# One step of a hybrid encoder on eight cores: the first prefix tile's products taken chunk by chunk during the start

## The chip, the cores and the metric

The kernel runs on the eight cores of one Trainium2 chip, as one program without exchange between cores. The metric is the device time in microseconds of the slowest core; 462.62 us is the median of three runs before the change (462.45 to 463.2).

## The reference

One layer of an encoder is applied to a prompt of 1024 tokens and to 8 sample streams of 16 tokens, with D_MODEL 1024:

```python
ada = silu(c) @ w_ada + b_ada                  # six sections: shift, scale, gain, twice
h = rmsnorm(x, g_pre_mix) * (1.0 + sc1) + sh1
q, f, i, g, bg, cg, xv = split(h @ w_in)
...
logf = logaddexp(log(lb), log1p(-lb) + log_sigmoid(f)); k = (1 - lb) * sigmoid(-f)
o, S = recurrence over tokens: S = exp(logf) * S + outer(k, i); o = q @ S
x = x + gt1 * rmsnorm(merge(o, short conv) @ w_o, g_post_mix)
h = rmsnorm(x, g_pre_ffn) * (1.0 + sc2) + sh2
x = x + gt2 * rmsnorm((silu(conv3(h @ w_gate)) * (h @ w_val)) @ w_down, g_post_ffn)
```

## The kernel before

Each core owns 128 prompt tokens, with 4 halo tokens ahead of them, and one sample stream of 16: T = 148 columns, held as X and M with the 1024 features in KD = 8 chunks of 128 partitions. The state of the recurrence before its own tokens it works out for itself, from PRE = 7 prefix tiles of 128 earlier tokens (`x_prefix`, four buffers): for each tile only the columns f and i of the input projection are needed, then logf, then a rank-128 update of the state.

**Start.** SyncE issues all DMAs in the order of `LOADS`, through seven slots of 1 MB (`raw`): for slot n it waits until what lay there is used up (`hold`). "ada" units 0 to 7 hold w_ada for the first shift and scale, one chunk of 128 features each; "main" units 0 to 3 hold the f and i columns, two feature chunks each. For each chunk a TensorE does `first_ada(a)` (the row of scale and shift), VectorE copies the row out, TensorE turns it into columns (`first_columns(a)`), VectorE finishes scale1 and shift1 (`first_modulation`, L711 to L720) and applies them to the own tokens (`own_h`, L725 and L728), and TensorE multiplies chunk a with the f and i weights for the own tokens (`own_f_i`, L1112). Row sums of squares for the norms come from TensorE with a matrix of ones (`mean_square`, L1140), ScalarE turns them into 1/rms (`rstd_of`).

**Prefix tiles.** Their f product must be close to exact float32, so operands are split into a high half in a fast format and the rest: `high_part` (ScalarE, L264) and `low_part` (GpSimd for units 0 to 2, VectorE for unit 3; L277) for the weights, `high_prefix` (ScalarE) and `low_prefix` (GpSimd, L381) for the tile. `prefix_product` (L1158) makes three passes over 8 chunks, 24 matmuls of 512 columns, once for f (part 0, signal `zf_mm`) and once for i (part 1, `zi_mm`). The loop over j runs on three engines at once: VectorE normalizes and modulates tile j+1 (`norm`, L767 and L769), ScalarE splits it, then `softplus` on tile j's f (L483 to L485), VectorE goes on to logf (L805 to L820), ScalarE copies i out (L516) and squares tile j+3's x (L428; squares(j + 4), for the own tokens are number 0), and GpSimd adds the 8 chunks of squares up (L397, three instructions). TensorE's order in pass j is written out: f product, mean_square(j + 3), suffix(j - 1) (needs logf), state(j - 2), i product, and two units of the second round of w_ada (`ada`, L1078).

**After the tiles** TensorE takes the remaining products n = 4 to 67 in order (`product`, L1216), with short work of the recurrence between them. Lower bounds of the forget gate are needed as columns (`lb_cols`) and as rows over all partitions (`lb_rows`, L687 to L707).

## Time and profile before

| what | before |
|---|---|
| median of three runs | 462.62 us |
| the profiled execution, its own time: slowest core, first to last instruction | 471.1 us (core 7) |
| same execution, core 0 | 463.7 us |
| TensorE busy, core 7 | 434.1 us (92%) |
| VectorE, ScalarE, GpSimd busy | 199.5, 134.5, 54.1 us |
| first product of the prefix tiles starts, core 7 | 67.49 us |
| product 4 starts, core 7 | 166.18 us |
| product 4 starts, core 0 | 164.87 us |

The profile gives, for one core, each instruction's start and length; a matmul of float32 operands is counted as two instructions. "Granted clock" is the share of TensorE's full clock of 2.4 GHz that it was given: 0.50 is 1.2 GHz. Idle time is put down to what ended it.

### The profile page before, as it was taken

How to read it: one execution, taken by the hardware profiler on the slowest of the kernel's cores; microseconds unless marked ns; L12 is line 12 of the kernel's file. 1: busy time of each engine (PE TensorE's matmuls, PEld its weight loads, DVE VectorE, ACT ScalarE, POOL GpSimd, SP SyncE). 2: the span in 40 equal slices, each digit the busy share in tenths (PEclk: the TensorE clock that was granted, in tenths of full speed). 3: DMA queues.
4: the chain of work that ended last, by engine and by line, in shares of the span. 5: the costliest groups of instructions: out<-in, count | busy, mean ns of one | idle time of the engine just before them, and what ended most of it. 6: DMA issues, size and time to landing. Idle time of an engine off the chain costs nothing.

```text
span 471.1 us, 7325 instructions; the slowest of 8 cores (462.6 to 471.1 us)
## 1 busy us (share of the span) xinstructions
PE 434.1 (92%) x3024; PEld 396.0 (84%) x3024; DVE 199.5 (42%) x439; ACT 134.5 (29%) x273; POOL 54.1 (11%) x41
## 2 busy tenths in 40 slices
PE   0579799999999999999999999969999999999993
PEld 0458596876788899999999997749999999999992
DVE  2756865769676625574512330072132232210002
ACT  1420436354653535303443401231110110111111
POOL 1141433543332000000000000020000000000000
PEclk9959798999999999899999899998899999899998
DMA  7997939398240025635654466999977766667201
GB/s 215 335 342 237 330 144 293 129 301 303 86 156 0 0 90 186 248 115 181 246 191 177 181 237 222 314 330 336 352 242 247 266 232 232 231 213 250 101 1 51
DMA packets 15296, 98.25 MB, mean 209 GB/s; under 512 B 1952, under 2 KB 2080, under 8 KB 4512
## 3 DMA queue, kind: packets, MB, share of 16 engines
q1 hardware_dynamic: 15264, 97.79, 61.0%
q8 instruction: 24, 0.39, 0.3%
q14 instruction: 8, 0.07, 0.1%
HBM read 96.60 MB, written 1.18 MB: 208 GB/s over the span
## 4 chain that ended last, share of the span: by engine, by line
PE 87%; DVE 8%; issue 2%; DMA 1%; ACT 1%; SPq 0%; ACTq 0%; DVEq 0%
PE p_products L1216 54%; PE p_products L1158 17%; PE p_products L1112 3%; PE p L1078 3%; DMA sb_param_cols<-cols 1%; PE p L1182 1%; PE p L1294 1%; DVE sb_modulations L720 1%; PE p L1140 1%; PE p L1101 1%; PE p L1091 1%; PE p L1301 1%; PE p L1348 1%; DVE sb_lb_rows L691 1%; PE p L1174 1%
## 5 line engine op out<-in xcount | busy, mean ns | idle before, releaser
L1216 PE MATMUL p_products<-sb_middle,sb_raw_weights 128*128 128x148 f32 x1280 | 174.8, 301 | 2.6 <-DVE sb_middle L970 2.6
L1216 PEld LDWEIGHTS p_products<-sb_middle,sb_raw_weights 128*128 128x128 f32 x1280 | 172.3, 200 | 3.0 <-DVE sb_middle L970 2.8
L1158 PE MATMUL p_products<-sb_weight_halves,sb_h_prefix_halves 128*128 128x512 f32 x336 | 81.5, 400 | 0.0
L1158 PEld LDWEIGHTS p_products<-sb_weight_halves,sb_h_prefix_halves 128*128 128x128 f32 x336 | 63.4, 192 | 16.6 <-issue 3.7
L1216 PE MATMUL p_products<-sb_hidden,sb_raw_weights 128*128 128x148 f32 x352 | 46.6, 296 | 0.0
L1216 PEld LDWEIGHTS p_products<-sb_hidden,sb_raw_weights 128*128 128x128 f32 x352 | 46.2, 196 | 0.0
L1038 DVE TENSOR_SCALAR sb_gate_conv<-sb_gate_with_history,sb_param_cols 128x148 f32<-128x148 f32 x22 | 5.5, 295 | 48.5 <-ACT sb_gate_with_history L652 48.5
L652 ACT ACTIVATE sb_gate_with_history<-p_products 128x296 f32<-128x296 f32 x11 | 4.6, 418 | 67.6 <-PE p_products L1216 67.6
L1112 PEld LDWEIGHTS p_products<-sb_middle,sb_raw_weights 128*128 128x128 f32 x128 | 21.1, 234 | 3.0 <-issue 2.2
L1112 PE MATMUL p_products<-sb_middle,sb_raw_weights 128*128 128x148 f32 x128 | 22.7, 342 | 0.0
L1061 DVE TENSOR_TENSOR sb_middle<-sb_middle,sb_rstd 128x592 f32<-128x592 f32 x2 | 1.5, 772 | 49.7 <-ACT sb_middle L614 49.7
L1140 PE MATMUL p<-sb_squares,sb_constants 128*128 128x128 f32 (+1 forms) x58 | 9.7, 317 | 13.4 <-ACT sb_squares L428 13.4
L1140 PEld LDWEIGHTS p<-sb_squares,sb_constants 128*128 128x128 f32 x58 | 9.1, 223 | 13.9 <-issue 13.6
L397 POOL TENSOR_TENSOR sb_squares<-sb_squares 128x512 f32<-128x512 f32 (+2 forms) x15 | 16.7, 1113 | 28.5 <-ACT sb_squares L428 27.7
L1216 PEld LDWEIGHTS p_products<-sb_merged,sb_raw_weights 128*128 128x128 f32 x128 | 16.5, 192 | 3.8 <-issue 2.5
L1216 PE MATMUL p_products<-sb_merged,sb_raw_weights 128*128 128x148 f32 x128 | 17.4, 294 | 1.1 <-DVE sb_merged L1024 1.1
L381 POOL TENSOR_TENSOR sb_h_prefix_halves<-sb_x_prefix,sb_h_prefix_halves 128x1024 fp32r<-128x1024 f32 x6 | 14.4, 2406 | 24.6 <-ACT sb_h_prefix_halves L446 24.6
L769 DVE TENSOR_SCALAR sb_x_prefix<-sb_x_prefix,sb_modulations 128x128 f32<-128x128 f32 x48 | 17.1, 427 | 0.2
L1078 PE MATMUL p<-sb_raw_weights,sb_silu_c 128*32 128x512 f32 x128 | 16.1, 624 | 0.0
L285 POOL TENSOR_TENSOR sb_middle<-sb_middle,sb_rstd 128x296 f32<-128x296 f32 x1 | 0.8, 819 | 130.6 <-ACT sb_rstd L586 130.6
L277 POOL TENSOR_TENSOR sb_weight_halves<-sb_raw_weights,sb_weight_halves 128x2048 fp32r<-128x2048 f32 x3 | 13.6, 4530 | 18.5 <-ACT sb_weight_halves L264 18.5
L1101 PEld LDWEIGHTS p<-sb_constants,sb_ada_rows 128*128 128x128 f32 x32 | 4.6, 207 | 13.1 <-DVE sb_ada_rows L714 13.1
(226 smaller groups left out, 483.9 us busy)
## 6 DMA issues: line engine op xcount, KB each, us to landing
sb_raw_weights<-w_main SPq DMA_DIRECT2D x52, 1024.0 KB, 6.4
sb_raw_weights<-w_ada SPq DMA_DIRECT2D x24, 1024.0 KB, 11.1
sb_raw_weights<-w_down SPq DMA_DIRECT2D x8, 1024.0 KB, 6.1
sb_x_prefix<-x_prefix SPq DMA_DIRECT2D x7, 512.0 KB, 11.8
sb_raw_weights<-w_down SPq DMA_DIRECT2D x4, 768.0 KB, 5.0
sb_x_own<-x_own SPq DMA_DIRECT2D x1, 592.0 KB, 6.0
y<-sb_middle SPq DMA_DIRECT2D x2, 296.0 KB, 2.2
sb_constants<-const SPq DMA_DIRECT2D x1, 442.0 KB, 7.5
```

The lines of the kernel that those rows point to most:

```text
L277: eng.tensor_tensor(halves[:, m, 1], unit(m), f32(halves[:, m, 0]), ALU.subtract).then_inc(sem(low_name(m)), 1)
L381: pool.tensor_tensor(hp[:, j % 2, 1], xp[:, j % X_SLOTS], f32(hp[:, j % 2, 0]), ALU.subtract) \
L397: last = pool.tensor_tensor(sq[:, 0:half, 0:P], sq[:, 0:half, 0:P], sq[:, half:2 * half, 0:P], ALU.add)
L691: link(dve.reciprocal(a, e))
L769: last = dve.tensor_scalar(x[:, k], x[:, k], scale1[:, k, 0:1], shift1[:, k, 0:1], ALU.mult, ALU.add)
L1038: last = dve.tensor_scalar(y[:, a], u, ffn_w[:, w, f:f + 1], None, ALU.mult)
L1078: last = pe.matmul(p6[COND * j:COND * (j + 1), :], silu_c[:, k, :], raw[:, n % RAW_SLOTS, j * 512:(j + 1) * 512], start=(k == 0), stop=(k ...
L1101: last = pe.matmul(p7[:, 2 * half:2 * half + 2], ada_rows[:, half * P:(half + 1) * P], group_rows, start=True, stop=True)
L1112: last = pe.matmul(pz[:, m // 2, m % 2 * T:(m % 2 + 1) * T], unit(a // 2)[:, at:at + P], M[:, a, :], start=opens, stop=opens, skip_group_c ...
L1140: last = pe.matmul(p4[:, 0:n], ones, sq[:, k, 0:n], start=(k == 0), stop=(k == KD - 1 or q >= 3))
L1158: last = pe.matmul(pz[:, bank, :], hp[:, j % 2, a, k, :], halves[:, k // 2, b, at:at + HW], start=(q == 0 and k == 0), stop=(q == 2 and k ...
L1216: last = pe.matmul(pz[:, bank, i * T:(i + 1) * T], unit(m)[:, at:at + P], moving[:, k0 + k, :], start=start, stop=stop, skip_group_check=n ...
```

## The change

Five things change in the stretch before and within the prefix tiles.

1. The f and i weights arrive in halves of 512 KB, one feature chunk each, in a new order (`half_load`, `SECOND_HALF_AFTER`), cols ahead of x_own; the masks of the recurrence (the larger part of `const`) arrive later; the lower-bound rows are no longer loaded.
2. `first_prefix(k)`: tile 0's six matmuls of chunk k (three passes, f and i) are done between the steps of the start, as soon as both halves of chunk k of weights and of the tile are there; pass 0 of the tile loop keeps no product. Accumulators move to other banks.
3. The lower-bound rows are made by TensorE: VectorE writes the column values on diagonals, TensorE multiplies with ones (`lower_bound_rows`), ScalarE copies.
4. The squares of the first three tensors are added up over the chunks before `mean_square` too (VectorE for 0 and 1, GpSimd for 2), which is then one product instead of eight.
5. All low halves are made by VectorE (`low_part`, `first_low`, `low_prefix`), in single chunks; GpSimd keeps only sums of squares. In exchange ScalarE applies scale and shift (`own_h`, `modulate`), in single chunks. The second round of w_ada is taken 0, 2, 3, 3 units a pass instead of 2, 2, 2, 2.

```diff
-ADA_AFTER, ROUND_AT = (2, 2, 2, 2, 0, 0, 0), {4: 1}
+ADA_AFTER, ROUND_AT = (0, 2, 3, 3, 0, 0, 0), {4: 1}
...
-LOADS = [("ada", 0), ("ada", 1), ("main", 0), ("ada", 2), ("ada", 3), ("main", 1), ("ada", 4), ("ada", 5), ("main", 2),
+LOADS = [("ada", 0), ("main", 0), ("ada", 1), ("ada", 2), ("main", 1), ("ada", 3), ("ada", 4), ("main", 2), ("ada", 5),
          ("ada", 6), ("main", 3), ("ada", 7)] + \
     [("ada", a) for a in range(KD, 2 * KD)] + [("main", m) for m in range(SPLIT, U_O)]
...
-X_FIRST, X_AFTER = (2, 3), {KD + 1: 4, KD + 3: 5, KD + 5: 6}
+X_AFTER = {KD - 1: 2, KD: 3, KD + 2: 4, KD + 4: 5, KD + 6: 6}
...
+SECOND_HALF_AFTER = {("ada", 1): 1, ("ada", 3): 3, ("ada", 5): 5, ("ada", 7): 7}
+ZF_BANK = (3, 0, 3, 0, 3, 0, 3)
+ZI_BANK = (None, 1, 2, 1, 2, 1, 2)
...
+        def low_part(dve, c):
+
+            dve.wait_ge(sem(f"fi_in{c}"), 16)
+            dve.wait_ge(sem("w_hi"), c + 1)
+            dve.tensor_tensor(fi_chunk(halves[:, c // 2, 1], c), fi_chunk(unit(c // 2), c), f32(fi_chunk(halves[:, c // 2, 0], c)),
+                              ALU.subtract).then_inc(sem("w_lo"), 1)
...
+                def half_load(c):
+                    sp.dma_start(fi_chunk(unit(c // 2), c), fi_chunk(io["w_main"][c // 2], c)).then_inc(sem(f"fi_in{c}"), 16)
...
+                    if kind == "main" and u < SPLIT:
+                        half_load(2 * u)
+                        return
...
-                sp.dma_start(lb_rows[:, 0], io["lb_rows"]).then_inc(sem("lb_in"), 16)
+                sp.dma_start(const[:, 0:N_EARLY], io["const"][:, 0:N_EARLY]).then_inc(sem("const_in"), 16)
                 for n in range(len(LOADS)):
                     load(n)
...
-                    last = pool.tensor_tensor(hp[:, 0, 1, ks], xp[:, 0, ks], f32(hp[:, 0, 0, ks]), ALU.subtract)
-                last.then_inc(sem("hp_lo"), 1)
-                for j in range(PRE - 1):
-                    if j + 3 <= PRE:
-
-                        pool.wait_ge(sem("sq"), j + 4)
-                        for half in (4, 2, 1):
-                            last = pool.tensor_tensor(sq[:, 0:half, 0:P], sq[:, 0:half, 0:P], sq[:, half:2 * half, 0:P], ALU.add)
-                            if half > 1:
-                                link(last)
-                        last.then_inc(sem("sq_sum"), 1)
-                    low_prefix(j + 1)
...
+                def modulate(j, k):
+
+                    act.wait_ge(sem("norm"), j + 2)
+                    act.wait_ge(sem("mods"), k + 1)
+                    x = xp[:, j % X_SLOTS, k]
+                    act.activation(x, x, ACT.Identity, scale=scale1[:, k, 0:1], bias=shift1[:, k, 0:1]).then_inc(sem("x_h"), 1)
+
+                def first_high(k):
+
+                    modulate(0, k)
+                    act.wait_ge(sem("x_h"), k + 1)
+                    act.activation(hp[:, 0, 0, k], xp[:, 0, k], ACT.Copy).then_inc(sem("hp_first_hi"), 1)
...
+                def own_h(a):
+
+                    act.wait_ge(sem("mods"), a + 1)
+                    for tokens, c in ((SAMP, 1), (PROMPT, 0)):
+                        last = act.activation(M[:, a, tokens], M[:, a, tokens], ACT.Identity, scale=scale1[:, a, c:c + 1],
+                                              bias=shift1[:, a, c:c + 1])
+                    link(last)
+                    act.activation(M[:, a, HALO_T], M[:, a, HALO_T], ACT.Copy, scale=halo_mask).then_inc(sem("h_own"), 1)
...
+                own_h(3)
+                first_high(1)
+                high_part(act, 4)
+                own_h(4)
+                first_high(2)
                 squares(2)
-                act.wait_ge(sem("x_first_h"), KD)
-                act.activation(hp[:, 0, 0, 4:], xp[:, 0, 4:], ACT.Copy).then_inc(sem("hp_hi"), 1)
+                high_part(act, 5)
+                own_h(5)
+                first_high(3)
...
+                own_h(7)
+                first_high(6)
+                modulate(0, 7)
+                act.wait_ge(sem("x_h"), KD)
+                act.activation(hp[:, 0, 0, KD - 1], xp[:, 0, KD - 1], ACT.Copy).then_inc(sem("hp_hi"), 1)
...
+                for k in range(KD):
+                    modulate(1, k)
+                high_prefix(1)
+                own_copy()
...
-                    if j + 1 < PRE:
+                    if 0 < j < PRE - 1:
+                        for k in range(KD):
+                            modulate(j + 1, k)
                         high_prefix(j + 1)
...
+                link(dve.tensor_tensor(log_lb, log_lb, lbs[:, 3], ALU.add))
+                dve.wait_ge(sem("const_in"), 16)
...
+                def sum_of_squares(q):
+
+                    dve.wait_ge(sem("sq"), q + 1)
+                    n = P if q else T
+                    for half in (4, 2, 1):
+                        last = dve.tensor_tensor(sq[:, 0:half, 0:n], sq[:, 0:half, 0:n], sq[:, half:2 * half, 0:n], ALU.add)
+                        if half > 1:
+                            link(last)
+                    last.then_inc(sem("sq_sum"), 1)
...
+                def first_low(k):
+
+                    dve.wait_ge(sem("hp_first_hi" if k < KD - 1 else "hp_hi"), k + 1 if k < KD - 1 else 1)
+                    dve.tensor_tensor(hp[:, 0, 1, k], xp[:, 0, k], f32(hp[:, 0, 0, k]), ALU.subtract) \
+                        .then_inc(sem("hp_first_lo"), 1)
...
+                sum_of_squares(0)
                 dve.wait_ge(sem("rstd"), 1)
...
+                low_part(dve, 2)
+                norm(1)
+                first_modulation(3)
+                low_part(dve, 3)
+                first_low(0)
+                first_modulation(4)
+                first_low(1)
+                low_part(dve, 4)
+                first_modulation(5)
...
+                    if 0 < j < PRE - 1:
+                        low_prefix(j + 1)
...
-                    pe.wait_ge(sem("sq"), q + 1)
+                    pe.wait_ge(sem("sq_sum"), q + 1)
...
+                    pe.matmul(p4[:, 0:n], ones, sq[:, 0, 0:n], start=True, stop=True).then_inc(sem("ms_mm"), 1)
+
+                def lower_bound_rows():
+
+                    for n, bank in enumerate((pz[:, ZF_BANK[0], :], p5[:, :])):
+                        pe.wait_ge(sem("lb_diagonal"), n + 1)
+                        pe.matmul(bank, ones, pt[:, n], start=True, stop=True).then_inc(sem("lb_mm"), 1)
+
+                def first_prefix(k):
+
+                    pe.wait_ge(sem("hp_first_lo"), k + 1)
+                    pe.wait_ge(sem("w_lo"), k + 1)
+                    if k == 0:
+                        pe.wait_ge(sem("lb_rows"), 2)
+                    for part, bank, done in ((0, zf(0), "zf_mm"), (1, zi(0), "zi_mm")):
+                        at = (k % 2 * 2 + part) * HW
+                        for q, (a, b) in enumerate(PASSES):
+                            last = pe.matmul(bank, hp[:, 0, a, k, :], halves[:, k // 2, b, at:at + HW],
+                                             start=(q == 0 and k == 0), stop=(q == 2 and k == KD - 1))
+                        if k == KD - 1:
+                            last.then_inc(sem(done), 1)
...
+                first_ada(0)
                 mean_square(0)
-                pe.wait_ge(sem("silu_c"), 1)
-                for a in range(KD):
-                    first_ada(a)
-
-                    if a >= 2:
-                        own_f_i(a - 2)
-                    first_columns(a)
-                    if a == 3:
-                        mean_square(1)
-                own_f_i(KD - 2)
+                lower_bound_rows()
+                first_columns(0)
+                first_ada(1)
+                first_columns(1)
+                own_f_i(0)
+                first_ada(2)
+                first_columns(2)
+                mean_square(1)
+                own_f_i(1)
+                first_ada(3)
+                own_f_i(2)
+                first_columns(3)
+                first_prefix(0)
+                first_ada(4)
+                own_f_i(3)
+                first_columns(4)
+                first_prefix(1)
+                first_ada(5)
+                own_f_i(4)
+                first_columns(5)
+                first_prefix(2)
                 mean_square(2)
-                own_f_i(KD - 1)
+                first_ada(6)
+                own_f_i(5)
+                first_columns(6)
+                first_prefix(3)
+                first_ada(7)
+                own_f_i(6)
+                first_columns(7)
+                first_prefix(4)
+                first_prefix(5)
+                own_f_i(7)
+                first_prefix(6)
+                first_prefix(7)
...
                     if j >= 1:
-                        pe.wait_ge(sem("hp_lo"), j + 1)
-                    if j < 2:
-                        pe.wait_ge(sem(f"bank{j}"), 1)
-                    else:
-                        pe.wait_ge(sem("softplus_used"), j - 1)
-                        pe.wait_ge(sem("dve_z"), j - 1)
-                    prefix_product(j, 0, j % 2).then_inc(sem("zf_mm"), 1)
+                        pe.wait_ge(sem("hp_hi"), j + 1)
+                        if j == 1:
+                            pe.wait_ge(sem("bank0"), 1)
+                        else:
+                            pe.wait_ge(sem("softplus_used"), j - 1)
+                            pe.wait_ge(sem("dve_z"), j - 1)
+                        prefix_product(j, 0).then_inc(sem("zf_mm"), 1)
                     if j + 3 <= PRE:
                         mean_square(j + 3)
                     if j >= 1:
                         suffix(j - 1)
                     if j >= 2:
                         state(j - 2)
-                    if j < 2:
-                        pe.wait_ge(sem(f"bank{2 + j}"), 1)
-                    else:
-                        pe.wait_ge(sem("v_rows"), j - 1)
-                    prefix_product(j, 1, 2 + j % 2).then_inc(sem("zi_mm"), 1)
+                    if j >= 1:
+                        if j <= 2:
+                            pe.wait_ge(sem(f"bank{j}"), 1)
+                        else:
+                            pe.wait_ge(sem("v_rows"), j - 1)
+                        prefix_product(j, 1).then_inc(sem("zi_mm"), 1)
                     if j in ROUND_AT:
                         ada_columns(ROUND_AT[j])
...
```

## Rows read from the trace of the kernel before

**Rows 1.** Spans and mean granted clock of two cores
```profile
core 0: 463.7 us, clock 0.955
...
core 7: 471.1 us, clock 0.937
```

**Rows 2.** TensorE in time, core 7 (start, us, line, operation, out<-in, count, idle)
```profile
13.37 3.72 PE L1140 MATMUL p<-sb_squares,sb_constants 128*128 128x148 f32 x16 [13.37 <-ACT sb_squares L428]
...
28.58 1.94 PE L1091 MATMUL p<-sb_raw_weights,sb_silu_c 128*32 128x256 f32 x16
30.45 3.73 PE L1112 MATMUL p_products<-sb_middle,sb_raw_weights 128*128 128x148 f32 x16
...
40.71 1.07 PE L1091 MATMUL p<-sb_raw_weights,sb_silu_c 128*32 128x256 f32 x16
41.71 2.28 PE L1112 MATMUL p_products<-sb_middle,sb_raw_weights 128*128 128x148 f32 x16
43.83 0.50 PE L1101 MATMUL p<-sb_constants,sb_ada_rows 128*128 128x2 f32 x4
...
67.49 6.05 PE L1158 MATMUL p_products<-sb_weight_halves,sb_h_prefix_halves 128*128 128x512 f32 x24
...
87.81 0.38 PE L1140 MATMUL p<-sb_squares,sb_constants 128*128 128x128 f32 x2
```

**Rows 3.** The chain that ended last, core 7 (start, us, what)
```profile
94.15 1.85 PE p L1078 x16
...
166.18 4.03 PE p_products L1216 x32
...
259.61 0.86 PE p L1344 x2
```

**Rows 4.** Windows of core 7: PE busy, granted clock, DMA share, GB/s
```profile
23.00:33.00 10.00, 6.54 (x46) 0.51 0.99 337
...
57.00:61.00 4.00, 4.00 (x26) 0.57 1.01 383
```

**Rows 5.** VectorE in time, core 7
```profile
23.31 3.10 DVE L720 TENSOR_SCALAR sb_modulations<-sb_modulations,sb_param_cols 128x2 f32<-128x2 f32 x1
...
45.87 1.22 DVE L781 TENSOR_TENSOR sb_x_prefix<-sb_x_prefix,sb_rstd 128x1024 f32<-128x1024 f32 x1
47.12 1.37 DVE L732 TENSOR_SCALAR sb_x_prefix<-sb_x_prefix,sb_modulations 128x128 f32<-128x128 f32 x5
...
63.62 2.28 DVE L277 TENSOR_TENSOR sb_weight_halves<-sb_raw_weights,sb_weight_halves 128x2048 fp32r<-128x2048 f32 x1
...
82.77 2.32 DVE L767 TENSOR_TENSOR sb_x_prefix<-sb_x_prefix,sb_rstd 128x1024 f32<-128x1024 f32 x1
85.13 2.72 DVE L769 TENSOR_SCALAR sb_x_prefix<-sb_x_prefix,sb_modulations 128x128 f32<-128x128 f32 x8
```

**Rows 6.** ScalarE in time, core 7
```profile
17.85 0.19 ACT L457 ACTIVATE sb_lb_cols<-sb_lb_cols 128x4 f32<-128x4 f32 x1
17.95 0.19 ACT L458 ACTIVATE sb_lb_cols<-sb_lb_cols 128x4 f32<-128x4 f32 x1
...
19.80 1.91 ACT L264 ACTIVATE sb_weight_halves<-sb_raw_weights 128x2048 fp32r<-128x2048 f32 x1 [0.19 <-DMA sb_raw_weights<-w_main]
...
73.57 0.60 ACT L483 ACTIVATE sb_logf_steps<-p_products 128x512 f32<-128x512 f32 x1 [0.20 <-PE p_products L1158]
...
78.51 0.31 ACT L440 ACTIVATE sb_rstd<-sb_rstd 128x128 f32<-128x128 f32 x1
...
81.35 1.05 ACT L428 ACTIVATE sb_squares<-sb_x_prefix 128x1024 f32<-128x1024 f32 x1
```

**Rows 7.** GpSimd in time, core 7
```profile
21.86 4.53 POOL L277 TENSOR_TENSOR sb_weight_halves<-sb_raw_weights,sb_weight_halves 128x2048 fp32r<-128x2048 f32 x1 [11.84 <-ACT sb_weight_halves L264]
...
82.48 3.75 POOL L397 TENSOR_TENSOR sb_squares<-sb_squares 128x512 f32<-128x512 f32 x3 [6.64 <-ACT sb_squares L428]
```

**Rows 8.** DMA of core 7, 0 to 62 us in 40 slices of 1.55 us
```profile
GB/s 0 141 247 187 272 295 311 312 322 322 344 338 322 349 365 354 317 349 333 349 296 365 349 344 174 11 359 254 248 259 280 367 272 275 344 352 383 328 402 412
```

More of the change, by code:

```diff
@@ L104, with landings @@
     LOADS += [("main", _m)] + [("ada", a) for a in ADA_LATE.get(N_O + _m - U_O, ())]
-X_FIRST, X_AFTER = (2, 3), {KD + 1: 4, KD + 3: 5, KD + 5: 6}
+X_AFTER = {KD - 1: 2, KD: 3, KD + 2: 4, KD + 4: 5, KD + 6: 6}
 LOAD_OF = {unit: n for n, unit in enumerate(LOADS)}
+SECOND_HALF_AFTER = {("ada", 1): 1, ("ada", 3): 3, ("ada", 5): 5, ("ada", 7): 7}
+ZF_BANK = (3, 0, 3, 0, 3, 0, 3)
+ZI_BANK = (None, 1, 2, 1, 2, 1, 2)
+def landings(n):
+    return sum(1 for i in range(n % RAW_SLOTS, n + 1, RAW_SLOTS) if not (LOADS[i][0] == "main" and LOADS[i][1] < SPLIT))
 X1_ORDER = (0, 1, 3, 2)
@@ new lines, in _ @@
+                first_low(2)
+                low_part(dve, 5)
+                first_modulation(6)
+                first_low(3)
+                low_part(dve, 6)
+                norm(2)
+                first_modulation(7)
+                first_low(4)
+                low_part(dve, 7)
+                first_low(5)
+                first_low(6)
+                first_low(7)
+                dve.wait_ge(sem("hp_first_lo"), KD)
+                dve.sem_inc(sem("hp_lo"), 1)
+                low_prefix(1)
@@ L1156, in prefix_product @@
+                def prefix_product(j, part):
+                    for q, (a, b) in enumerate(PASSES):
+                        if q == 2 and part == 0:
+                            pe.wait_ge(sem("hp_lo"), j + 1)
                         for k in range(KD):
                             at = (k % 2 * 2 + part) * HW
[L1158 removed]
+                            last = pe.matmul(zi(j) if part else zf(j), hp[:, j % 2, a, k, :], halves[:, k // 2, b, at:at + HW],
```

240 lines of the change are left out of this document (110 added, 130 removed).

## The prediction, made before the changed kernel had run

> **What bounds the kernel now.** I read first the spans of the cores: 471.1 us on core 7, 463.7 on core 0 [rows 1]. The median of the runs shown is 462.62, some 8.5 below the profiled execution's own time. I make the sum on core 7, for the stretch up to product 4, which starts at 166.18 [rows 3]; core 0 starts it 1.3 us earlier (the table above), so most of what core 7 has more lies behind the change. The difference I find there I take off the median. From product 4 on TensorE takes the same work in the same order, 92% of the whole span it is busy, and nothing behind the loop is changed but one wait on masks that land 100 us early. So the time moves by as much as the start of product 4 does, one for one.
>
> Then TensorE in order of time [rows 2]. It has two stretches. From 67.49 on it is never idle up to product 4 on core 7; before 67.49 it works at eight steps of about 5 us and waits between them. What the reader is to see is the length of the same group at different times: `first_ada` takes 1.94 us at 28.58 and 1.07 at 40.71, `own_f_i` 3.73 at 30.45 and 2.28 at 41.71. The windows say why: from 23 to 33 the granted clock is 0.51, from 57 to 61 it is 0.57, that is, mostly 1.2 GHz [rows 4], each time after sparse work. VectorE shows a second cost: one operation on two columns, 0.23 us elsewhere, takes 3.10 us and ends at 26.41, just when GpSimd's low half of 4.53 us, begun at 21.86, ends at 26.39 [rows 5, 7]. It recurs with the two other low halves of GpSimd, partly on the path. The Trainium skill (SBUF — State Buffer, "SBUF: two separate sides") has VectorE and GpSimd share one pair of ports as a lock that is held for the whole instruction; by that rule the new loop would still have its wait at `norm`, where these rows show 2.32 against 1.22 us beside GpSimd's sums [rows 5, 7], and I keep 2.3 there.
>
> **When the data are there.** Summing the GB/s row over slices of 1.55 us, 4.58 MB have come at 18.0 us [rows 8]; that is what lies up to main unit 0, and ScalarE, which waited for it, starts at 19.80 [rows 6]. So a transfer lands 1.8 us after its bytes are through. In the new order ada 0 has 1.98 MB up to its end (10.1 + 1.8 = 11.9 us), ada 1 lands at 16.8, ada 2 at 23.0, ada 3 at 27.4, ada 7 at about 47.5, its half unit at 49. All are ahead of need from ada 4 on: slots are freed early enough. The x tile behind `hp_lo` 1 and the ada units queued behind it on SyncE issue near 62 us and are wanted from 85 on; were that cover gone, their 12 us of flight would stand on the path.
>
> **The start, step by step.** Per item, end to start [rows 2]: `first_ada` 1.0 (1.9 slow), `own_f_i` 2.1 (3.75 slow), `first_columns` 0.5. `first_prefix` is 6 of 24 matmuls in 5.7 us: 1.4. VectorE: three small operations 0.78, a low half of one chunk 1.22 (half of 2.28 and a bit), `first_low` 0.3, from 1.37 for five [rows 5].
> TensorE begins with ada 0 at 11.9, slow as its first work was before (16 instructions in 3.72 us). `first_ada(0)` 1.9, mean_square 0.5, two products of 512 columns: 0.86 each at full clock [rows 3], so 1.7 slow, both: 17.7. That is what lower-bound rows cost here, 3.9 us with the 0.5; they take the place of 3.72 us of mean_square, and of VectorE's own work on the rows. Columns, VectorE's small operations and its first low half bring chunk 1's columns to 21.2. `own_f_i(0)` slow 24.9; ada 2, columns and mean_square(1) 27.9; `own_f_i(1)`, half slow, 30.5; ada 3 31.5; `own_f_i(2)` 33.6; columns 34.2; then TensorE waits for VectorE: 0.8 + 1.2 + 0.3 gives 36.5, and `first_prefix(0)` ends at 37.9.
> Three steps follow (a = 4, 5, 6): 1.0 + 2.1 + 0.5, a wait of 1.15 for scale, shift and low half, and 1.4: 6.2 each, with a short mean_square 18.7 in all: 56.6. The last step: 1.0 + 2.1 + 0.5 + 1.15 + 1.4 + 0.1 + 1.4 + 2.1 + 1.4 + 1.4 = 12.6: 69.2. One more fall of the clock as from 57 to 61 costs 1.7: the start ends at 70.9, tile 0 done. Bounds: everything at full clock from `first_ada(1)` on and no fall, 66; three falls and a half, 77.
> ScalarE is not in the way: some 28 us of work between 5 and 60, and each `own_h` (about 0.9) ends before its product is next. VectorE has about 45 us of work from 8 to 65, the GpSimd stalls gone.
>
> **The loop.** Softplus of tile 0 starts with its f product, 0.7 before the end: S = 70.2, against 73.57 before [rows 6]. From there before and after have the same chain to the squares of tile 3: S + 7.8 to the squares (81.35), GpSimd 3.75 from 82.48 to 86.23 [rows 6, 7], so 12.7 us. Before, TensorE filled this with tile 0's i product, two ada units and tile 1's f product, and was ready at 87.81 [rows 2]. After, it has only tile 1's f product, 5.7 us, done at 76.6, for pass 0 has neither products nor ada units; mean_square(4) stands ahead of suffix(0) and the i product in its queue, and waits for the sums until 82.9. That is a new wait of 6.3 us, on the path. Then 78.4 us as before (87.81 to 166.18), and the two ada units moved behind it, 1.85 [rows 3]. After such idling the clock falls, as from 23 on; from rows: two ada steps' worth of slow work, 1.7 to 3 us at most, 0 at least; I take 1.8.
> Product 4: 70.2 + 12.7 + 78.4 + 1.85 + 1.8 = 164.95, against 166.18: 1.2 us earlier. 462.62 - 1.2 = 461.4.
> The other chain, ScalarE and VectorE, must keep up. Before, a pass took 15.2 us, of which scale and shift on VectorE 2.72 for eight [rows 5]. After, ScalarE does them, in series too: small operations there start 0.10 apart at 4 columns, one of 128 columns takes 0.31 [rows 6]; between 0.15 and 0.31 each, I take 0.23, 1.8 for eight. VectorE's low half, 1.22, goes partly into its 0.7 us wait for `lse`: +0.5. A pass is then 14.8 to 15.4, and with S it stays about 2.4 us ahead of TensorE to the end. The Trainium skill (VectorE: DVE Perf Modes, "The TRN2 errata") charges ScalarE a fixed 224 cycles for each operation from SBUF, 0.29 us at 128 columns by its 1.2 GHz; by that figure five passes lose 2.5 to 3 us, and the sum would come out some 0.5 later.
>
> **Rivals.** (a) The start runs faster: TensorE's dense `first_prefix` between light steps keeps the clock up. For it: of 6.2 us of a step 3.5 are dense products, in two groups. Against: it begins slow, and the wait ahead of `first_prefix(0)` is 2.3 us. The end of the start is then 66 to 68 and product 4 comes 4 to 6 us earlier: 457.5.
> (b) Slower: the clock. At 1.2 GHz one whole step (ada 0.9, own 1.6, prefix 1.4) costs 3.9 us more, and the 6.3 us wait stays. The break-even is a start that ends at 72.1; one slow step more than I count gives 74.8 and 465. For it: from 57 to 61 the clock was low though TensorE is counted busy throughout [rows 4], and the new steps have 1.15 us of waiting in each 6.2. The Trainium skill (TensorE: Matmul & The Clock Gate, Part 1) calls the throttled clock the default and full speed what activity releases.
> (c) No change: the tile taken out of the loop comes back whole as waiting. 12.3 us of products leave; 6.3 come back as the wait, the start grows by 3.4, and 1.8 + 1.85 by clock and ada. A start that ends at 71.5 to 73 gives this.
>
> **Chances and range.** Forecast, a gain of 1 to 3.5 us: 0.35. (a): 0.13. (c), within 0.2% (0.9 us), which is about what a measurement of this kernel can tell from no change: 0.21. (b): 0.31. Faster 0.48, same 0.21, slower 0.31. The forecast alone spans 459.1 to 461.7. The range must take in both ends of the start, 66 and near 76: -5 and +4.4: 457.3 to 467.
>
> **What the profile after would show.** No operation of VectorE over 2 us with a tiny tile before 60 us; the last L1112 and tile 0's last product at 68 to 73 us; TensorE idle for 5 to 7 us after tile 1's f product, ended by GpSimd's sum; a granted clock of 0.5 right behind it; product 4 at 163 to 167. Wrong would be: a start that ends before 66 or after 76, an order in which squares of tile 3 are ready earlier than 12.7 us after S, or ScalarE's eight operations above 0.35 us each, so that suffix waits for logf in each pass.

## The result, and the profile after

The change makes the kernel slower: 466.3 us (466.0 to 467.1, three executions) against 462.85 us (462.45 to 463.26, five), ratio 1.0079 with an interval of 1.0062 to 1.0096. The forecast was 461.4, a gain; the time lies in the stated range of 457.3 to 467, on the other side of no change. In some executions of every kernel, the one before too, some cores run at a granted clock of 0.94 or less and 7 to 75 us longer; all times and spans below leave these cores out, and where a run had many of them, it says how many executions or cores its numbers are from.

The spans of the cores in the profiled execution of the changed kernel, which took 466.32 us; before, cores 0 and 7 were shown in [rows 1].

```profile
core 0: 462.7 us, clock 0.975
...
core 5: 464.5 us, clock 0.971
core 6: 459.5 us, clock 0.976
core 7: 461.6 us, clock 0.980
```

TensorE of core 5, the slowest one, in order of time (start, us, engine, line, operation, out<-in, count, idle before). It answers to [rows 2]: L1178 is `first_ada`, L1199 `own_f_i`, L1241 `first_prefix`, L1253 `prefix_product`, L1224 `mean_square`, L1230 the lower-bound rows.

```profile
12.39 1.94 PE L1178 MATMUL p<-sb_raw_weights,sb_silu_c 128*32 128x256 f32 x16 [12.39 <-DMA sb_raw_weights<-w_ada]
...
14.91 1.92 PE L1230 MATMUL p_products<-sb_logf_steps,sb_constants 128*128 128x512 f32 x2
16.62 1.45 PE L1230 MATMUL p<-sb_logf_steps,sb_constants 128*128 128x512 f32 x2
...
31.11 1.93 PE L1178 MATMUL p<-sb_raw_weights,sb_silu_c 128*32 128x256 f32 x16 [2.11 <-DMA sb_raw_weights<-w_ada]
32.97 3.03 PE L1199 MATMUL p_products<-sb_middle,sb_raw_weights 128*128 128x148 f32 x16
...
38.49 0.97 PE L1241 MATMUL p_products<-sb_weight_halves,sb_h_prefix_halves 128*128 128x512 f32 x3 [2.16 <-DVE sb_h_prefix_halves L792]
...
40.09 1.07 PE L1178 MATMUL p<-sb_raw_weights,sb_silu_c 128*32 128x256 f32 x16
...
57.41 0.96 PE L1241 MATMUL p_products<-sb_weight_halves,sb_h_prefix_halves 128*128 128x512 f32 x3 [1.02 <-DVE sb_h_prefix_halves L792]
...
70.63 0.85 PE L1241 MATMUL p<-sb_weight_halves,sb_h_prefix_halves 128*128 128x512 f32 x3
...
71.45 5.74 PE L1253 MATMUL p_products<-sb_weight_halves,sb_h_prefix_halves 128*128 128x512 f32 x24
83.94 0.80 PE L1224 MATMUL p<-sb_squares,sb_constants 128*128 128x128 f32 x2 [6.75 <-POOL sb_squares L402]
...
85.39 7.38 PE L1253 MATMUL p_products<-sb_weight_halves,sb_h_prefix_halves 128*128 128x512 f32 x24
```

The window right behind the wait on core 5 (us, busy times, granted clock, DMA share, GB/s):

```profile
84.00:87.00 3.00, 3.00 (x8) 2.52 (x9) 0.00 (x0) 2.97 (x8) 0.00 (x0) 0.50 0.45 188
```

Four things are to be seen. Tile 0 is done at 71.3 (70.9 was forecast), and the steady steps wait 1.02 us for `first_low` (1.15 forecast). Tile 1's f product is followed by a wait of 6.75 us, on all eight cores, that GpSimd's sum of squares ends (6.3 forecast); behind it the granted clock is 0.50, and the next product takes 7.38 us instead of 5.74. But on core 5 `first_ada(3)` waits for its DMA until 31.11, where I had its data at 27.4, and it and the product behind it run slow once more.

Product 4 (L1311) starts at 164.3 to 168.2 us on the eight cores, 166.5 in the mean; in the kernel before, read from the same view of all eight cores, at 164.1 to 166.0, 165.0 in the mean. So the mean core reaches it 1.5 us later and the slowest 2.2 us later. Both differences are smaller than the 3.5 us between the medians. So by these two profiles the loss is not all ahead of product 4.

The chain that ended last on core 5 (start, us, what), of the pass that begins at 87.00, and its end.

```profile
87.00 0.59 ACT sb_logf_steps L536
...
92.90 1.23 DVE sb_h_prefix_halves L798
...
95.83 0.69 DVE sb_logf_halves L906
96.52 2.25 DVE sb_x_prefix L833
99.58 2.41 ACT sb_x_prefix L451 x6
102.04 0.94 issue
102.98 0.59 ACT sb_logf_steps L536
...
159.55 0.70 DVE sb_logf_halves L906
160.30 0.72 PE p L1266 x2
...
167.87 2.14 PE p_products L1311 x17
```

From softplus (L536) to softplus it is 15.98 us here and 15.7 to 16.0 in each of the five passes, on ScalarE and VectorE alone; 15.2 before, and 14.8 to 15.4 forecast. On all eight cores the chain between 100 and 150 us is these two engines'.

In the kernel before, this stretch was all TensorE on core 7. On its cores 0 to 3, whose granted clock was 0.955 to 0.965 where core 7's was 0.937, it was not: there the chain of the other engines ended last up to 100.8 us, and TensorE waited for it. Core 0 (L1140 is `mean_square`):

```profile
100.81 0.46 PE L1140 MATMUL p<-sb_squares,sb_constants 128*128 128x128 f32 x2 [1.00 <-POOL sb_squares L397]
```

Where the 0.8 us of the changed kernel's pass come from can be read in core 5's ScalarE and VectorE, to be held against [rows 5, 6].

```profile
65.19 0.48 ACT L451 ACTIVATE sb_x_prefix<-sb_x_prefix,sb_modulations 128x128 f32<-128x128 f32 x1
...
82.81 3.19 ACT L451 ACTIVATE sb_x_prefix<-sb_x_prefix,sb_modulations 128x128 f32<-128x128 f32 x8 [2.70 <-DVE sb_x_prefix L833]
...
98.79 3.19 ACT L451 ACTIVATE sb_x_prefix<-sb_x_prefix,sb_modulations 128x128 f32<-128x128 f32 x8 [3.01 <-DVE sb_x_prefix L833]
```

```profile
92.90 1.23 DVE L798 TENSOR_TENSOR sb_h_prefix_halves<-sb_x_prefix,sb_h_prefix_halves 128x1024 fp32r<-128x1024 f32 x1
...
96.44 2.32 DVE L833 TENSOR_TENSOR sb_x_prefix<-sb_x_prefix,sb_rstd 128x1024 f32<-128x1024 f32 x1
```

Scale and shift (L451) take 3.19 us for eight, 0.40 each in a row and 0.48 alone, 0.47 more than VectorE's 2.72 [rows 5]. The rest of the 0.8, 0.3, is by difference what of the low half's 1.23 us (L798) sticks out of the wait for ScalarE in which it is done.

### The profile page after: what moved, and what is told of

It reads as the page before. It is cut to its first block, busy times and chain, and to the rows that moved or that the text cites. A ratio compares the mean times of both kernels' runs of the same rounds, so it can differ in the third digit from the quotient of the medians.

```text
span 464.5 us, 7349 instructions; the slowest of 8 cores (459.5 to 464.5 us)
## 1 busy us (share of the span) xinstructions
PE 419.2 (90%) x2986; PEld 377.3 (81%) x2986; DVE 177.2 (38%) x386; ACT 165.5 (36%) x362; POOL 25.6 (6%) x33
## 4 chain that ended last, share of the span: by engine, by line
PE 66%; DVE 14%; ACT 8%; DMA 5%; issue 4%; SPq 1%; ACTq 0%; DVEq 0%
PE p_products L1311 52%; DMA sb_raw_weights<-w_ada 5%; ACT sb_x_prefix L451 3%; PE p_products L1199 3%; DVE sb_x_prefix L833 2%; DVE sb_h_prefix_halves L798 1%; PE p L1178 1%; PE p L1414 1%; PE p_products L1253 1%; PE p L1165 1%; ACT sb_logf_steps L537 1%; ACT sb_logf_steps L538 1%; DVE sb_logf_halves L906 1%; DVE sb_logf_steps L892 1%; DVE sb_logf_steps L889 1%
## 5 line engine op out<-in xcount | busy, mean ns | idle before, releaser
L1311 PE MATMUL p_products<-sb_middle,sb_raw_weights 128*128 128x148 f32 x1280 | 169.5, 295 | 3.1 <-DVE sb_middle L1057 3.1
L1311 PEld LDWEIGHTS p_products<-sb_middle,sb_raw_weights 128*128 128x128 f32 x1280 | 166.8, 195 | 3.8 <-DVE sb_middle L1057 3.6
L1253 PE MATMUL p_products<-sb_weight_halves,sb_h_prefix_halves 128*128 128x512 f32 x288 | 70.5, 401 | 0.9 <-DVE sb_h_prefix_halves L798 0.9
L1253 PEld LDWEIGHTS p_products<-sb_weight_halves,sb_h_prefix_halves 128*128 128x128 f32 x288 | 54.7, 193 | 15.3 <-issue 2.5
L1311 PE MATMUL p_products<-sb_hidden,sb_raw_weights 128*128 128x148 f32 x352 | 44.9, 289 | 0.0
L1311 PEld LDWEIGHTS p_products<-sb_hidden,sb_raw_weights 128*128 128x128 f32 x352 | 44.5, 190 | 0.0
L451 ACT ACTIVATE sb_x_prefix<-sb_x_prefix,sb_modulations 128x128 f32<-128x128 f32 x56 | 23.0, 480 | 15.4 <-DVE sb_x_prefix L833 15.4
L707 ACT ACTIVATE sb_gate_with_history<-p_products 128x296 f32<-128x296 f32 x11 | 4.6, 418 | 62.7 <-PE p_products L1311 62.7
L1178 PE MATMUL p<-sb_raw_weights,sb_silu_c 128*32 128x256 f32 x128 | 10.3, 447 | 15.7 <-DMA sb_raw_weights<-w_ada 15.7
L1178 PEld LDWEIGHTS p<-sb_raw_weights,sb_silu_c 128*32 128x32 f32 x128 | 3.8, 121 | 19.3 <-issue 14.3
L1199 PEld LDWEIGHTS p_products<-sb_middle,sb_raw_weights 128*128 128x128 f32 x128 | 17.3, 197 | 2.5 <-issue 2.5
L1311 PEld LDWEIGHTS p_products<-sb_merged,sb_raw_weights 128*128 128x128 f32 x128 | 16.3, 190 | 3.8 <-issue 2.5
L1199 PE MATMUL p_products<-sb_middle,sb_raw_weights 128*128 128x148 f32 x128 | 18.8, 301 | 0.0
L1311 PE MATMUL p_products<-sb_merged,sb_raw_weights 128*128 128x148 f32 x128 | 17.2, 292 | 1.1 <-DVE sb_merged L1111 1.1
L889 DVE SCALAR_TENSOR_TENSOR sb_logf_steps<-p_products,sb_logf_steps 128x512 f32<-128x512 f32 x7 | 4.8, 692 | 34.4 <-ACT sb_logf_steps L538 34.4
L536 ACT ACTIVATE sb_gate_softplus<-p_products 128x296 f32<-128x296 f32 x12 | 5.0, 416 | 36.2 <-PE p_products L1311 36.2
L1165 PE MATMUL p<-sb_raw_weights,sb_silu_c 128*32 128x512 f32 x128 | 15.4, 598 | 0.3 <-DMA sb_raw_weights<-w_ada 0.3
L1127 DVE SCALAR_TENSOR_TENSOR sb_gate_conv<-sb_gate_with_history,sb_param_cols,sb_gate_conv 128x148 f32<-128x148 f32 x44 | 14.4, 370 | 0.8
```

The source lines that it names most:

```text
L451: act.activation(x, x, ACT.Identity, scale=scale1[:, k, 0:1], bias=shift1[:, k, 0:1]).then_inc(sem("x_h"), 1)
L536: link(act.activation(t, z, ACT.Abs))
L889: dve.scalar_tensor_tensor(pt[:, 0], z, 0.0, pt[:, 1], ALU.min, ALU.subtract).then_inc(sem("dve_z"), 1)
L1127: last = dve.scalar_tensor_tensor(y[:, a], u, ffn_w[:, w, f:f + 1], y[:, a], ALU.mult, ALU.add)
L1165: last = pe.matmul(p6[COND * j:COND * (j + 1), :], silu_c[:, k, :], raw[:, n % RAW_SLOTS, j * 512:(j + 1) * 512], start=(k == 0), stop=(k ...
L1178: last = pe.matmul(p6[COND * j:COND * (j + 1), 0:2 * P], silu_c[:, k, :], raw[:, n % RAW_SLOTS, k * 2 * P:(k + 1) * 2 * P], start=(step == ...
```

## The experiments

Each was run beside the kernel before on its chip. "The loop" is the time from the first product of `prefix_product` to product 4. In the changed kernel it is 96.25 us on all cores (96.2 to 96.3); the first product starts at 68.0 to 72.0, 70.3 in the mean.

**1. The wait alone.** In pass 1 the i product goes ahead of mean_square(4) and suffix(0), so that TensorE fills the wait.

```diff
-                    if j + 3 <= PRE:
+                    if j + 3 <= PRE and j != 1:
                         mean_square(j + 3)
...
                         prefix_product(j, 1).then_inc(sem("zi_mm"), 1)
+                    if j == 1:
+                        mean_square(4)
+                        suffix(0)
```

> TensorE's order alone is changed: in pass 1 the i product of tile 1 goes ahead of mean_square(4) and suffix(0). Theory A (the chain of VectorE and ScalarE sets the end of the loop, 16.0 us a pass, because scale and shift cost ScalarE 0.40 us a chunk): TensorE's wait of 6.75 us shrinks to about 1 us and its waits further on grow by as much; product 4 starts as before the edit, within 0.7 us, and the time stays at 466.5 +-1. Theory B (the wait for the sums of squares and the slow clock behind it are what was lost): product 4 starts 5 to 7 us earlier, 460 to 462.

TensorE of core 0:

```profile
81.78 0.49 PE L1224 MATMUL p<-sb_squares,sb_constants 128*128 128x128 f32 x2 [1.35 <-POOL sb_squares L402]
...
84.98 3.92 PE L1253 MATMUL p_products<-sb_weight_halves,sb_h_prefix_halves 128*128 128x512 f32 x16 [0.39 <-ACT sb_h_prefix_halves L463]
92.03 2.11 PE L1253 MATMUL p_products<-sb_weight_halves,sb_h_prefix_halves 128*128 128x512 f32 x8 [3.13 <-DVE sb_h_prefix_halves L798]
97.74 0.79 PE L1224 MATMUL p<-sb_squares,sb_constants 128*128 128x128 f32 x2 [3.60 <-POOL sb_squares L402]
```

465.94 us, ratio 1.0037 (1.0011 to 1.0063). The wait falls from 6.75 to 1.35 us, and then 0.39, 3.13 and 3.60 follow: for the high half of tile 2, its low half, and the next sums. The loop stays at 96.3 to 97.1, close to what Theory A expected. TensorE's wait alone is not what sets the loop. On cores 0 to 3 the chain that ends last is still ScalarE's and VectorE's; on cores 4 to 7 TensorE's own work ends last for some part of the loop, on core 5 from 97.2 us on. So the two chains are equal within 0.8 us here.

**2. The loop's engines as before.** Scale and shift in the loop by VectorE again, low halves by GpSimd; the start as changed.

```diff
+                    if full:
+                        link(last)
+                        for k in range(KD):
+                            last = dve.tensor_scalar(x[:, k], x[:, k], scale1[:, k, 0:1], shift1[:, k, 0:1], ALU.mult, ALU.add)
...
-                    if 0 < j < PRE - 1:
-                        low_prefix(j + 1)
```

> The start stays as changed; in the loop, from tile 2 on, scale and shift are VectorE's again and the low half GpSimd's, as before the change. Theory A: a pass of the two engines is 15.2 us again, five passes give 4 us, of which only the 1.45 us show that TensorE waited at passes 4 to 6, as its own 6.75 us wait now sets the end: product 4 about 1.5 us earlier, 465. Theory B alone: no change, 466.5, since the 6.75 us wait stays.

```profile
73.51 5.74 PE L1266 MATMUL p_products<-sb_weight_halves,sb_h_prefix_halves 128*128 128x512 f32 x24
86.00 0.79 PE L1237 MATMUL p<-sb_squares,sb_constants 128*128 128x128 f32 x2 [6.75 <-POOL sb_squares L408]
...
87.45 2.76 PE L1266 MATMUL p_products<-sb_weight_halves,sb_h_prefix_halves 128*128 128x512 f32 x6
```

462.75 us, ratio 0.9974 (0.9952 to 0.9996), against 466.3 and 1.0079, though the 6.75 us wait is whole. Product 4 starts 1.5 us earlier in the mean (165.0), as expected; the time was expected at 465 and is better. The loop is 93.5 to 94.1 us, which is what the forecast's sum came to (164.95 - 70.9 = 94.05). On all eight cores the chain between 100 and 150 us is TensorE's again. Moving scale, shift and low halves cost the loop 2.2 to 2.8 us. This edit alone takes back the whole loss, and somewhat more than the loop accounts for: the mean core is 3.1 us faster (459.0 against 462.1).

**3. Both.** Edits 1 and 2 together.

> Both edits together. If the two chains run side by side and the later one counts, product 4 starts 4 to 5 us earlier than in the changed kernel (set by the two engines, 5 passes of 15.2 us after logf of tile 0 at 80.6): 462. Theory B alone: as the reordered kernel, no more. Theory A alone: as the kernel with the engines of before, no more.

```profile
82.04 0.49 PE L1237 MATMUL p<-sb_squares,sb_constants 128*128 128x128 f32 x2 [1.36 <-POOL sb_squares L408]
...
97.16 0.80 PE L1237 MATMUL p<-sb_squares,sb_constants 128*128 128x128 f32 x2 [6.64 <-POOL sb_squares L408]
```

463.92 us, ratio 1.0000 (0.9977 to 1.0022). The expected 462 was missed: the wait for the sums isn't filled, it moves one pass on, where mean_square(5) again stands ahead of the i product, and takes 6.64 us there. Loop 94.4 to 95.9.

**4. Scale and shift shared.** Edit 1, and four chunks by VectorE beside four by ScalarE.

```diff
-                        for k in range(KD):
+                        for k in range(4, KD):
                             modulate(j + 1, k)
...
+                    if q >= 3:
+                        for k in range(4):
+                            last = dve.tensor_scalar(x[:, k], x[:, k], scale1[:, k, 0:1], shift1[:, k, 0:1], ALU.mult, ALU.add)
```

> The i product first, and scale and shift of tiles 2 to 6 shared: VectorE takes chunks 0 to 3 (0.34 us each) while ScalarE takes 4 to 7 (0.40 each). Theory A: a pass of 14.3 us, product 4 near 160 us, set by TensorE's own work again, 7 us earlier than in the changed kernel: 459 to 460. Theory B: as the reordered kernel alone.

462.71 us, ratio 0.9984 (0.9956 to 1.0012). The loop is 93.7 to 94.1, 2.6 to 3.0 us less than in run 1, from which it differs by the shared scale and shift alone; waits of 1.4, 2.13 and up to 3.60 remain, the last again for the sums of pass 2. The expected 459 to 460 was missed too, and for the reason of run 3.

**5. The order in every pass.** Run 4, and in all passes from 1 on TensorE takes f product, i product, mean_square, suffix, state.

```diff
                         prefix_product(j, 1).then_inc(sem("zi_mm"), 1)
+                        if j + 3 <= PRE:
+                            mean_square(j + 3)
+                        suffix(j - 1)
+                    if j >= 2:
+                        state(j - 2)
```

> Start as changed. In the loop scale and shift are shared 4 and 4 between VectorE and ScalarE, and TensorE's order in each pass from 1 on is f product, i product, mean_square, suffix, state. Theory AB (two chains side by side: the two engines' 14.3 us a pass, and TensorE's waits for sums and logf, which moved on by one pass when only pass 1 was reordered): no wait of TensorE above 2 us, product 4 some 88.5 us behind the first loop product against 96.25 in the changed kernel: 7 to 8 us less, 458 to 459. Theory A alone: as the shared kernel without the new order, 463.

```profile
81.53 0.49 PE L1231 MATMUL p<-sb_squares,sb_constants 128*128 128x128 f32 x2 [1.37 <-POOL sb_squares L402]
...
90.32 7.57 PE L1260 MATMUL p_products<-sb_weight_halves,sb_h_prefix_halves 128*128 128x512 f32 x32 [2.08 <-DVE sb_h_prefix_halves L800]
...
132.37 0.63 PE L1222 MATMUL p<-sb_constants,sb_ada_rows 128*128 128x128 f32 x4 [0.67 <-ACT sb_rstd L442]
```

Of the loop's waits three remain, 1.37, 2.08 and 0.67 us. The loop is 89.3 us on all cores (88.5 expected), 7 less than in the changed kernel and 4.7 less than run 4; product 4 starts at 157.6 to 160.4. None of its executions has a whole time to set beside the others, but 14 cores of five of them have: 448.9 to 457.6 us, 453.3 in the mean, against 462.1 for the changed kernel's mean core and 460.1 for that of the kernel before on this chip. No run has the new order in every pass with scale and shift on ScalarE alone.

**6. The start's order.** The changed kernel, with `first_columns(a)` ahead of `own_f_i(a - 1)` and `first_prefix` one step later from chunk 3 on, so that scale, shift and low half are made while TensorE works.

```diff
                 first_ada(3)
-                own_f_i(2)
                 first_columns(3)
-                first_prefix(0)
+                own_f_i(2)
                 first_ada(4)
-                own_f_i(3)
+                first_prefix(0)
                 first_columns(4)
-                first_prefix(1)
+                own_f_i(3)
```

> Loop as changed. In the start, from chunk 3 on, TensorE does first_columns(a) ahead of own_f_i(a-1), and first_prefix one step later, so that VectorE's copy, scale, shift and low half lie beside products. Theory S (the start is one chain of TensorE and VectorE from first_ada(4) on, 6.2 us a step of which 1.15 are waiting): the first loop product starts 5 to 7 us earlier, the loop follows unchanged, 96.2 us to product 4: 460 to 461. Rival (the start is bound by the arrival of ada 7 and of the last half unit, near 50 us): at most 2 us earlier, 464 to 465.

461.93 us, from one execution. The first product of the loop starts at 64.1 to 68.3 (mean 66.1), 4.1 us earlier where 5 to 7 were expected; the loop is 95.8 to 96.0. The 1.02 us waits of each step are gone but for the last, 0.5 and less. In their place TensorE waits for w_ada in the steps before, 0.8 to 2.5 us each time, so that the arrival of weights begins to set the start. Repeated on another chip as **run 11**:

> The changed kernel with TensorE's order in the start alone, once more, for its time: one run without a low clock gave 461.9, spans of cores 451.9 to 460.2, and product 4 at 159.9 to 164.1. The theory that the start's end moves the time one for one expects 461 to 462.5, 4 to 5 us under the changed kernel, ratio to before 0.996 to 1.000. Rival: the median is within 1.5 us of the changed kernel's 466.5.

461.51 us (460.53 to 462.42, five executions), ratio 0.9968 (0.9950 to 0.9985); first product at 66.3 in the mean. So a start that ends 4.0 us earlier gives 4.8 us of time, on two chips; the ratio to the kernel before falls by 1.1%.

**7. All three.** The orders of runs 5 and 6 and the shared scale and shift; repeated as **run 10**.

> The new order of the start and that of the loop, with shared scale and shift. If the two add up: 12 to 14 us less than the changed kernel, 452 to 454, and faster than the kernel before by 2%. If the loop then waits for its tiles' squares or transfers instead: 455 to 459.

> The kernel with the three repairs once more, unedited, on another chip, for its time beside the kernel before: cores at a granted clock of 0.97 gave 446.6 to 453.0 us against 459.0 to 464.2 of the kernel before. Product 4 at 154.4 to 159.2 us then; if product 4's start sets the time, the median is 462.9 - 8.5 = 454 (452 to 456), ratio 0.978 to 0.985. Rival: what it gains before product 4 is lost behind it, and the ratio is above 0.99.

Run 7 has no whole time that counts; the four cores that count in its profiled execution took 446.6, 450.1, 452.7 and 453.0 us, and 16 of all its executions 450.4 in the mean. Run 10 has one execution, 453.49 us, against 462.78 us of the kernel before beside it (462.62 to 463.40, five executions): 9.3 us less, and 12.8 less than the changed kernel, as expected if the two gains add up. In run 10 the loop is 88.8 to 90.9, product 4 at 154.0 to 158.9.

**8. Whole units.** The changed kernel with each unit of f and i weights loaded by one DMA of 1 MB, at the place of its first half.

```diff
                     if kind == "main" and u < SPLIT:
-                        half_load(2 * u)
+                        sp.dma_start(unit(u), io["w_main"][u]).then_inc(sem(f"fi_in{2 * u}"), 16)
                         return
...
-                        half_load(SECOND_HALF_AFTER[LOADS[n]])
```

> The changed kernel with one edit: each f and i unit is loaded by one DMA of 1 MB at the place of its first half, so that half as many transfers are under way and none is of 512 KB. Compared with the changed kernel's spread in the start (first product of the loop at 68.0 to 72.0 us over its cores, mean 70.3; ada 3's product at 29 to 33 us). Theory D (the half transfers lower the rate at which weights come, which delays ada 3 and makes the spread): the rate shows no dips to 170 to 250 GB/s between 10 and 25 us, first_ada(3) at 28 to 30 on all cores, loop's first product at 67 to 69, time 2 us under the changed kernel's 466.5: 464 to 465. Rival O (order alone counts: bytes are bytes): ada 1 and ada 3 come 1.5 us later, since 512 KB more lie ahead of them, start 0 to 1.5 us later, time 466 to 468. The loop's part, first product to product 4, stays at 96.25 by both.

Two windows of the start, core 5 (us, busy times, granted clock, DMA share, GB/s), first of the changed kernel, then of this one:

```profile
10.00:26.00 16.00, 10.88 (x78) 6.24 (x78) 9.70 (x22) 6.87 (x13) 0.00 (x0) 1.00 0.99 285
24.00:40.00 16.00, 10.76 (x80) 8.07 (x80) 6.78 (x15) 6.41 (x16) 0.00 (x0) 0.89 0.98 291
```

```profile
10.00:26.00 16.00, 12.46 (x91) 7.81 (x92) 9.57 (x22) 6.88 (x14) 0.00 (x0) 1.00 1.00 335
24.00:40.00 16.00, 11.78 (x100) 9.68 (x100) 6.23 (x13) 7.15 (x15) 0.00 (x0) 1.00 0.99 337
```

On the eight cores the rate from 10 to 26 us is 285 to 294 GB/s in the changed kernel and 334 to 340 here; in the kernel before it was 330 to 336. With the same bytes to load and the DMA engines as busy, the halves cost 14% of the rate; why is not shown. `first_ada(3)` starts at 27.8 to 29.3 (29.3 to 31.7 in the changed kernel), the first product of the loop at 68.2 in the mean and 69.3 at the latest, 2.0 and 2.6 us earlier, as Theory D expected. The loop is unchanged, 96.2 to 96.4 on the six cores that count. From 24 to 40 us four cores are granted 1.00 throughout, one in the changed kernel. The spans of these six cores are 456.3 to 461.8 against 459.5 to 464.5, and 32 cores of all executions took 458.3 in the mean, against 462.1. The Trainium skill (DMA: Bandwidth & Descriptors, "Bandwidth") advises transfers of 1 MiB or more for a good share of the peak; this pair of runs agrees, though with DMAs of 512 KB among others of 1 MB.

**9. All three and whole units.**

> The kernel with all three repairs (TensorE's order in the start, its order in the loop, scale and shift halved between VectorE and ScalarE) and the whole units of the run before. Theory D: 1 to 2 us under the kernel with the three repairs alone. Rival O: the same or up to 1.5 us above it. By both the part from the loop's first product to product 4 is 89 to 90.5 us.

```profile
core 1: 449.2 us, clock 0.978
...
core 6: 442.8 us, clock 0.994
core 7: 450.5 us, clock 0.974
```

One execution, 452.27 us; cores 442.8 to 450.5 (mean 445.8; 449.4 for six of run 10's). The first product of the loop starts at 62.7 in the mean against 65.7. Theory D expected 1 to 2 us less than run 10: the two times differ by 1.2, the mean cores by 3.6. It is the fastest kernel of the study, some 10.5 us (2.3%) under the kernel before, by this one execution; its mean core, 445.8, stands against 459.1 in five executions of the kernel before.

**12. The kernel before, unedited,** for the spread of its cores.

> The kernel before, unedited, for the start of product 4 on each core in an execution whose two dies run alike: 164 to 166 us by the profile read for the prediction; spans of the cores 458 to 462.

Product 4 starts at 164.1 to 166.6 us on six cores; the other two are at 169.6 and 170.9, outside what was expected, since their loop starts 5 us late. The loop is 97.6 us on all eight, and on all eight TensorE waits 0.97 to 0.99 us for the sums in pass 2. Four cores, those two among them, can be followed further and need 293.0 to 294.9 us from there to the end. In the profiled execution of the changed kernel it is 294.0 to 297.0.

## Why the prediction was wrong

The start and TensorE's new wait were foreseen, and the sign came out wrong because of one step, the chain of ScalarE and VectorE, whose margin was too small for its uncertainty and was read on a core that is not typical.

*The start.* Right: 71.3 for 70.9, the steps of 6.2 us, the waits of 1.02 in them, the long small operations of VectorE gone (none above 2 us). Two errors cancelled in it. `first_prefix(0)` ended at 40.2 where I had 37.9, because ada 3 came late and the clock fell behind that wait: I took the rates of [rows 8] for the new halves too, and they run at 290 where whole units run at 335 (run 8). From there I had 31.3 us and it took 31.15, but the fall of the clock that I charged 1.7 us for did not come on core 5; on cores 0 to 4 it comes there, behind the 2.16 us wait ahead of `first_prefix(0)`, and `first_ada(4)` takes 1.7 to 1.9 us. What I did not see is the spread: 68.0 to 72.0 over the cores, 70.25 in the mean, and the slowest core is the metric.

*The wait of 6.3 us.* Right in place, cause and size, 6.75 measured, and right that the clock falls behind it, to 0.50: the product takes 7.38 us instead of 5.74, 1.6 us of the 1.8 charged. The Trainium skill (SBUF — State Buffer, "SBUF: two separate sides") was rightly taken to keep VectorE's norm long beside GpSimd's sums: L833 takes 2.32 us at 96.44, beside sums that run from 95.86 to 99.89, and 1.22 at 145.26, where no sums are left.

*"The other chain, ScalarE and VectorE, must keep up."* This is the step that failed. I priced ScalarE's eight operations at 0.23 us each, 1.8 in all, between bounds of 0.15 and 0.31, and concluded that the chain stays 2.4 us ahead to the end. They take 0.40 each, 3.2 in all, above my upper bound. With the low half the pass became 0.8 us longer, where I had taken 0.4 shorter and allowed 0.2 longer. Five passes take 79.4 us on core 5 against 75.1 on core 0 before, 4.3 more, and the margin of 2.4 is gone: the chain ends last. The loop takes 96.25 instead of 94.05, and run 2, which undoes the move of scale, shift and low halves and nothing else, gives back 93.5 to 94.1. I had named the threshold (0.35 each) as what would make the forecast wrong, but gave it no case of its own in the chances: slower was carried by the clock alone. The nearest row was the wrong kind. An operation of four columns, and one with a constant scale (0.31 at 128 columns), don't bound one that takes scale and bias from two columns. The Trainium skill (VectorE: DVE Perf Modes, "The TRN2 errata") gave an estimate of 0.29 by its fixed cycles, nearer than mine and still below the trace's 0.40 to 0.48.

The margin itself did not exist where I should have read it. Core 7 of the profile before, on which I made the whole sum, ran at a granted clock of 0.937: tile 0's two products take 6.05 and 6.57 us there, against 5.73 and 5.74 on core 0. These slow products hid TensorE's wait of 1.0 us for GpSimd's sums in pass 2, which stands on cores 0 to 3 of that profile and on all cores in run 12. On these cores the two chains were of one length before the change already.

*The subtraction from the median.* I took product 4 of core 7, 166.18, as what the kernel before does. Its cores reach it at 165.0 in the mean. So 1.1 us of my gain of 1.2 was the choice of a late core. The same sum with core 0's rows (its mean_square(4) at 85.92, product 4 at 164.71) is 70.2 + 12.7 + 78.8 + 1.85 + 1.8 = 165.35, 0.6 us later than before instead of 1.2 earlier. For the mean core -1.2, +1.1, +2.2 for the loop and -0.65 for the start (70.25 where I had 70.9) give +1.5, as product 4 shows. Over 29 executions of the kernel before, on the chip of runs 1 to 4, and three of the changed one the mean core lost 2.5 (459.6 to 462.1) and the slowest 3.1 (461.6 to 464.6); the two medians differ by 3.5.

*What stays open.* Some 1 us lies behind product 4: 295.5 us to the end in the mean of the changed kernel's eight cores, against 294.3 on four cores in run 12, but 293.9 to 294.6 also in runs 1 to 4, 6 and 11, which have the changed kernel's work there. So it looks like that one execution's; no second profile of the changed kernel shows it. The starts differ from one execution to the next by as much: the mean core of the kernel before reaches product 4 at 165.0 in one profile and at 166.4 in run 12, and runs 1 to 5, which share the changed start, begin the loop at 69.8 to 71.2 in the mean. The loop's 96.25 and 97.6 us are free of this.

*The rivals.* The slower one, (b), gave 465 and came nearest, but by another mechanism: it wanted one more slow step in the start. (a) was right in one point, that the steps with dense products keep the clock up: 1.00 from 60 to 71 us on core 5. (c), that tile 0's products come back as waiting, describes TensorE's idle time well, and runs 1 and 3 show why filling it gains nothing: there were two chains of nearly one length, TensorE's and the other engines', and shortening either exposes the other. With both shortened the loop loses 7 us (run 5). The sum under (c) counts the two ada units where they arrive (1.85) and not where they leave (2.2 on core 7); as written it comes to a loss of 1.05 us, where the forecast's own terms give the gain of 1.2. The range's lower end is 457.6 by its own -5, not 457.3.

## What to carry to other kernels

Where work moves from one engine to another in a loop of several engines, price the loop of every engine that the data go round, and take the price from a row of the same form (operand kinds and width), or widen the bound to twice the nearest row. Read margins on several cores, and not on one whose granted clock is low: slow products hide waits. If two chains come out within a few per cent of each other, the forecast is the longer one, and a repair has to shorten both. In this kernel a wait in TensorE's own queue was worth filling in every pass or not at all: filled in one, it stood again in the next.

## What the runs showed of the hardware

- Loading f and i weights in halves of 512 KB (4 KB a partition) among units of 1 MB took the rate from 334 to 340 down to 285 to 294 GB/s on all eight cores, at a DMA share of 0.98 to 1.01 both times (run 8 against the changed kernel, 10 to 26 us).
- ScalarE's scale and bias from columns, 128 x 128 float32: 0.48 us alone, 0.40 in a row; with a constant scale 0.31 [rows 6]; VectorE's scale and shift, the same work, 0.34 in a row.
- The granted clock is recorded as 1.00 from 10 to 26 us on core 5, yet the first `first_ada` takes 1.94 us there, the second 1.07, and the two lower-bound products 1.92 and 1.45 where one of that size takes 0.86 [rows 3]: TensorE's first work is slow and the record doesn't show it.
